# Cutting the three pipeline stages of a state-space scan into parts and issuing the parts of three chunks in turn

## What was changed

F is cut in two: F1 is the load and the norm with its transposes, F2 the projections and the dt chain. S is cut in three: "a" is everything up to the cast of B and C, "b" the diagonal part of a full chunk, "c" the part that uses and updates the state, with `ssd_post` behind it. The loop now issues F1 of chunk `it`, Sa of `it - 2`, C of `it - 1`, Sb of `it - 2`, F2 of `it`, Sc of `it - 2`. No operation is added or taken away. The sample step behind the loop still calls `ssd_chunk` with all its parts.

```diff
-            def ssd_chunk(full, dtm_ap_t, ST_f, ST_b):
+            def ssd_chunk(full, dtm_ap_t, ST_f, ST_b, parts="abc"):
...
+                if "a" in parts:
+                    (av, p1, acs, toe, dec, xdt, xw2, xcb as before)
...
-                if full:
+                if full and "b" in parts:
                     transpose4(xcb, lambda jj: xcb[:, jj * 128:(jj + 1) * 128], BCT, BCT[:, :, :].rearrange("p c t -> p (c t)"))
...
                     K.op("act", lambda e: e.copy(ysum[:], yd[:, :]), r=[yd], w=[ysum])
+                if full and "c" in parts:
                     yo = npf()
...
+                if "c" in parts:
+                    (cs_, STf, STb as before)
...
-            def front(j, xsrc, full):
-                xt = xts[j % 2]
-                K.dma("sp", xt[:], xsrc, w=[xt])
-                norm_T(wk, xt, 0, hT, hT[:, :, :])
+            def front(j, xsrc, full, parts="ab"):
+                if "a" in parts:
+                    xt = xts[j % 2]
+                    K.dma("sp", xt[:], xsrc, w=[xt])
+                    norm_T(wk, xt, 0, hT, hT[:, :, :])
+                if "b" not in parts:
+                    return None, None
...
-            for it in range(len(jl) + 2):
-                if it < len(jl):
-                    stage_F(jl[it])
-                if 1 <= it <= len(jl):
-                    stage_C(jl[it - 1])
-                if it >= 2:
-                    stage_S(jl[it - 2])
+            nj = len(jl)
+            for it in range(nj + 2):
+                if it < nj:
+                    stage_F1(jl[it])
+                if it >= 2:
+                    stage_S(jl[it - 2], "a")
+                if 1 <= it <= nj:
+                    stage_C(jl[it - 1])
+                if it >= 2:
+                    stage_S(jl[it - 2], "b")
+                if it < nj:
+                    stage_F2(jl[it])
+                if it >= 2:
+                    stage_S(jl[it - 2], "c")
```

More of the change, by code:

```diff
@@ L671, in conv_dt @@
                          r=[ps], w=[xc])
-            def ssd_chunk(full, dtm_ap_t, ST_f, ST_b):
[L674 to L689, removed]
-                nbc = 512 if full else 256
-                K.op("act", lambda e: e.copy(xcb[:, 0:nbc], xc[:, 512:512 + nbc]), r=[xc], w=[xcb])
-                if full:
@@ new lines, in ssd_chunk @@
+            def ssd_chunk(full, dtm_ap_t, ST_f, ST_b, parts="abc"):
+                nbc = 512 if full else 256
+                if "a" in parts:
+                    K.op("dve", lambda e: e.tensor_tensor(av[:], dtm_ap_t[:], Aneg[:], ALU.mult), r=[dtm_ap_t, Aneg], w=[av])
+                    p1 = npf()
+                    K.op("pe", lambda e: e.matmul(p1[:, 0:8], onesf[:], av[:], start=True, stop=True), r=[onesf, av], w=[p1])
+                    K.op("pe", lambda e: e.matmul(p1[:, 8:16], tri[:], av[:], start=True, stop=True), r=[tri, av], w=[p1])
+                    K.op("act", lambda e: e.copy(acs[:], p1[:, 8:16]), r=[p1], w=[acs])
+                    K.op("dve", lambda e: e.tensor_tensor(toe[:], p1[:, 0:8], acs[:], ALU.subtract), r=[p1, acs], w=[toe])
+                    K.op("act", lambda e: e.activation(toe[:], toe[:], AF.Exp), r=[toe], w=[toe])
+                    K.op("act", lambda e: e.activation(dec[:], p1[:, 0:8], AF.Exp), r=[p1], w=[dec])
+                    xs3 = xc[:, 0:512].rearrange("p (h d) -> p h d", d=64)
+                    K.op("dve", lambda e: e.tensor_tensor(xdt[:].rearrange("p (h d) -> p h d", d=64), xs3,
+                                                          dtm_ap_t[:].unsqueeze(2).to_broadcast([128, 8, 64]), ALU.mult),
+                         r=[xc, dtm_ap_t], w=[xdt])
+                    K.op("dve", lambda e: e.tensor_tensor(xw2[:].rearrange("p (h d) -> p h d", d=64),
+                                                          xdt[:].rearrange("p (h d) -> p h d", d=64),
+                                                          toe[:].unsqueeze(2).to_broadcast([128, 8, 64]), ALU.mult),
+                         r=[xdt, toe], w=[xw2])
+                    nbc = 512 if full else 256
+                    K.op("act", lambda e: e.copy(xcb[:, 0:nbc], xc[:, 512:512 + nbc]), r=[xc], w=[xcb])
+                if full and "b" in parts:
@@ L734, in ssd_chunk @@
                     K.op("dve", lambda e: e.tensor_tensor(ysum[:], ysum[:], ytmp[:], ALU.add), r=[ysum, ytmp], w=[ysum])
[L735 to L745, removed]
+                if "c" in parts:
+                    cs_ = npf()
+                    for g in range(2):
+                        K.op("pe", lambda e, g=g: e.matmul(cs_[:, g * 256:(g + 1) * 256], xcb[:, g * 128:(g + 1) * 128],
+                                                           xw2[:, g * 256:(g + 1) * 256], start=True, stop=True),
+                             r=[xcb, xw2], w=[cs_])
+                    K.op("dve", lambda e: e.tensor_tensor(ST_f[:].rearrange("p (h d) -> p h d", d=64),
+                                                          ST_f[:].rearrange("p (h d) -> p h d", d=64),
+                                                          dec[:].unsqueeze(2).to_broadcast([128, 8, 64]), ALU.mult),
+                         r=[ST_f, dec], w=[ST_f])
+                    K.op("dve", lambda e: e.tensor_tensor(ST_f[:], ST_f[:], cs_[:, :], ALU.add), r=[ST_f, cs_], w=[ST_f])
+                    K.op("act", lambda e: e.copy(ST_b[:], ST_f[:]), r=[ST_f], w=[ST_b])
             def ssd_post(ysrc, zps, col0):
@@ L801, in bind, with stage_F1, stage_F2 @@
                 dtr, dtm, zs = dtrs_[j % 3], dtms_[j % 3], zss_[j % 3]
-            def stage_F(j):
+            def stage_F1(j):
+                bind(j)
+                front(j, xcat[j * 128:(j + 1) * 128, :], j >= NPRE, parts="a")
+            def stage_F2(j):
                 bind(j)
                 full = j >= NPRE
-                pd, pz = front(j, xcat[j * 128:(j + 1) * 128, :], full)
+                pd, pz = front(j, xcat[j * 128:(j + 1) * 128, :], full, parts="b")
                 pd_ap = pd[:, 0:8]
@@ L817, in stage_C, with stage_S @@
                     K.dma("sp", convp_o, xbc[125:128, :], r=[xbc])
-            def stage_S(j):
+            def stage_S(j, part):
                 bind(j)
                 full = j >= NPRE
-                ssd_chunk(full, dtm, STf, STb)
-                if full:
+                ssd_chunk(full, dtm, STf, STb, parts=part)
+                if full and part == "c":
                     ssd_post(ysum, None, (j - NPRE) * 128)
             jl = list(range(NT)) if not os.environ.get("KFAST") else list(range(46, 52))
-            for it in range(len(jl) + 2):
-                if it < len(jl):
-                    stage_F(jl[it])
-                if 1 <= it <= len(jl):
+            nj = len(jl)
[5 more added lines that the diff above has]
+                if 1 <= it <= nj:
                     stage_C(jl[it - 1])
                 if it >= 2:
-                    stage_S(jl[it - 2])
+                    stage_S(jl[it - 2], "b")
[3 more added lines that the diff above has]
+                    stage_S(jl[it - 2], "c")
             bind(0)
```

## What the kernel has to compute

```python
h = RMSNorm(x);  h @ w_in -> [q | k | v | z | xBC | dt]
xBC = silu(causal depthwise conv of width 4 over xBC);  xs, B, C = split(xBC)
dt = softplus(dt + dt_bias);  a = dt * (-exp(a_log));  a_cs = cumsum(a) in the chunk of 128 positions
y_diag = (C B^T * exp(a_cs_l - a_cs_s), lower triangle) @ (xs * dt)
state  = state * exp(a_cs at the end) + B^T (xs * dt * exp(a_cs at the end - a_cs))
y      = y_diag + exp(a_cs) * (C @ state at the chunk's start) + d_skip * xs
out    = grouped RMSNorm(y * silu(z)) * g_ssm
```

## Baseline

| | before |
|---|---|
| time, median of 2 runs | 4954.37 us (4950.01 to 4958.74) |
| the profiled execution's own time | 4941.84 us |
| its span on the slowest core (core 1) | 4940.5 us |
| busy on that core: TensorE, VectorE, ScalarE, GpSimd | 50%, 31%, 33%, 20% |
| SSD phase on that core | from about 1590 to 3465 us |
| TensorE matmuls, VectorE, ScalarE, GpSimd busy in 1590 to 3465 | 814, 676, 736, 576 us |
| mean granted TensorE clock over the span | 0.68 of 2.4 GHz |

### Its profile

How to read it: one execution, slowest core, us unless ns; L and a number is a source line. 1 busy time by engine, 2 the same in 40 slices (tenths; PEclk the granted TensorE clock), 3 DMA queues, 4 the chain that set the end, 5 groups by cost and what they waited for, 6 DMA issues and landing times.

```text
span 4940.5 us, 51841 instructions; the slowest of 8 cores (4908.7 to 4940.5 us)
## 1 busy us (share of the span) xinstructions
PE 2463.2 (50%) x15110; PEld 1246.6 (25%) x15110; DVE 1513.5 (31%) x2234; ACT 1639.4 (33%) x3234; POOL 981.4 (20%) x755
## 2 busy tenths in 40 slices
PE   0333455656653444444444434443327668585755
PEld 0111233334432222222222211211113223132323
DVE  0100123323322333333333333334213434232342
ACT  0222345545542333333333444443212121121211
POOL 0222111111143333333333322222100001010100
PEclk9656666665655666666666666666558879797876
DMA  9365434200055000000000000000030303122144
GB/s 128 108 95 100 103 86 114 69 19 27 19 169 171 26 22 22 22 22 26 22 22 22 17 13 9 13 9 1 19 113 32 116 24 111 60 87 84 52 147 135
DMA packets 130665, 302.96 MB, mean 61 GB/s; under 512 B 13676, under 2 KB 59628, under 8 KB 128696
## 3 DMA queue, kind: packets, MB, share of 16 engines
q1 hardware_dynamic: 128344, 232.59, 14.5%
q0 software_dynamic: 2048, 67.06, 7.9%
HBM read 312.29 MB, written 87.90 MB: 81 GB/s over the span
## 4 chain that ended last, share of the span: by engine, by line
PE 42%; ACT 16%; DVE 14%; DMA 12%; issue 9%; POOL 4%; ACTq 0%; SPq 0%; DVEq 0%; POOLq 0%
PE pf L309 13%; PE pf L988 5%; PE pf L973 3%; PE pf L466 3%; DMA wup<-wb_up 3%; PE pf L486 3%; ACT t L297 3%; ACT t L294 3%; DVE t L303 3%; DVE STf L740 2%; PE pb L300 2%; PE pb L316 2%; DVE t L683 2%; PE pf L660 2%; PE pf L932 1%
## 5 line engine op out<-in xcount | busy, mean ns | idle before, releaser
L654 POOL TENSOR_TENSOR xw<-t 128x768 bf16<-128x768 f32 (+1 forms) x260 | 555.6, 2165 | 873.3 <-PE pf L664 766.6
L300 PE MATMUL pb<-identb,t 128*128 128x128 bf16 x1072 | 132.1, 301 | 928.2 <-ACT t L297 928.2
L309 PE MATMUL pf<-wz,t 128*128 128x512 bf16 (+2 forms) x1696 | 388.7, 402 | 96.6 <-DVE t L303 96.6
L303 DVE TENSOR_TENSOR t<-pb,cst 128x1024 bf16<-128x1024 bf16 x134 | 164.1, 1225 | 769.6 <-PE pb L300 769.6
L316 PE MATMUL pb<-identb,t 128*128 128x128 bf16 x672 | 99.4, 302 | 546.5 <-ACT t L448 284.0
L300 PEld LDWEIGHTS pb<-identb,t 128*128 128x128 bf16 x1072 | 101.0, 135 | 985.4 <-issue 985.4
L476 DVE TENSOR_TENSOR P<-E,cbf 128x512 bf16<-128x512 bf16 (+1 forms) x674 | 271.5, 405 | 213.5 <-ACT E L474 98.3
L471 ACT ACTIVATE E<-pf,kbias 128x512 bf16<-128x512 f32 x544 | 318.2, 770 | 16.8 <-PE pf L486 15.5
L309 PE MATMUL pf<-wqkv,t 128*128 128x512 bf16 x664 | 271.2, 588 | 50.0 <-DVE t L303 50.0
L978 POOL TENSOR_TENSOR t<-rl 128x512 bf16<-128x512 f32 (+1 forms) x80 | 72.9, 911 | 1079.6 <-PE pf L973 886.7
L973 PE MATMUL pf<-t,wup 128*128 128x512 bf16 (+1 forms) x1280 | 260.2, 371 | 33.7 <-DMA wup<-wb_up 24.9
(11 more groups left out here) (191 smaller groups left out, 4150.0 us busy)
## 6 DMA issues: line engine op xcount, KB each, us to landing
xt<-xcat SPq DMA_DIRECT2D x96, 512.0 KB, 3.6
wup<-wb_up SPq DMA_DIRECT2D x80, 512.0 KB, 3.6
wdn<-wb_down SPq DMA_DIRECT2D x40, 1024.0 KB, 5.2
ckf<-ck SPq DMA_DIRECT2D x64, 256.0 KB, 4.0
cvf<-cv SPq DMA_DIRECT2D x64, 256.0 KB, 3.8
wks<-ck POOLq DMA_DIRECT2D x4, 4088.0 KB, 23.5
wvs<-cv POOLq DMA_DIRECT2D x4, 4088.0 KB, 22.2
wb_up<-w_up POOLq DMA_DIRECT2D x2, 4096.0 KB, 41.9
```

Of the source, the lines that this page charges most:

```text
L300: K.op("pe", lambda e, j=j: e.transpose(p[:, j * 128:(j + 1) * 128], xn[:, j * 128:(j + 1) * 128], identb[:]), r=[xn, identb], w=[p])
L303: K.op("dve", lambda e: e.tensor_tensor(dst_ap, p[:, :].rearrange("p (k t) -> p k t", t=128), g, ALU.mult), r=[p, gcols], w=[dst])
L309: K.op("pe", lambda e, kc=kc: e.matmul(ps[:, 0:ncols], hT_ap[:, kc, :], W[:, kc, col0:col0 + ncols], start=(kc == 0), stop=(kc == 7)), r=[ ...
L654: K.op("pool", lambda e, i=i: e.tensor_tensor(cur[i][:, 0:ncol], src_x[:, 0:ncol], cw[:, i, 0:ncol], ALU.mult), r=[src_x, cw], w=[cur[i]])
```

## Timing with the edit

The kernel now needs 2.4% less time.

The changed kernel takes 4833.51 us, median of 9 runs (4816.79 to 4887.55), beside 4953.46 (8 runs) for the kernel before: a ratio of 0.976, 95% interval 0.9737 to 0.9784. The forecast was 4841. A few runs, 4887.55 here and 5028.57 of the kernel before, take over 1% longer with part of the cores at a lower granted clock, and the ratios and comparisons, unlike the medians, leave such runs out. The profiled execution of the changed kernel takes 4820.72 us, its span on core 4 4819.4.

What follows compares the result with a forecast made beforehand. No engine bounds the SSD phase; a chain through all of them does. 4941.84 - 155 - 5 + 47 = 4829 us for the profiled execution, 12.5 under the median, so 4841; range 4765 to 4940.

Steps and rivals of the forecast that it cites:

- The bound, and that it is a ring through all engines: SSD phase: no engine busy half the time; a chain through all sets the iteration, 23.89 us prefix, 44.82 full.
- Zero to the decay's end, 4.8 us: Prefix, from second xbc copy: mask product slips in and decay waits, or mask product waits and decay follows; 4.8 to 4.9.
- Rival 2: Prefix: neither mask product nor decay waits for GpSimd; 3.1 us, iteration 18.9, 235 gained, time 4761; chance 0.10.
- rival 1: Prefix: GpSimd wins both races, decay ends at 6.5 us, iteration 22.3, 75 gained, time 4921; chance 0.17.
- To the norm, 1.47: Prefix: from the end of state times decay to the next norm, 1.30 us plus a gap of 0.17.
- Norm to convolution, 6.35: Prefix: 5.70 us to where projections started before, plus 0.65 for `av` and two small matmuls.
- Convolution to the second copy, 8.0, from 7.4 to 8.5: Prefix: convolution and projection matmuls in the other order; 7.4 us if TensorE's clock rises early, 8.5 as before.
- GpSimd's products hidden: Prefix: products end 8.2 us after the second copy, convolution starts at 12.6, leaving 4.4 us of cover.
- 47 x 3.3 = 155: Prefix gain in us: 47 iterations, each going from 23.89 to 20.6 us.
- A full iteration 48.2: Full chunks: 48.2 us against 44.82, lock waits costing 3.3; 47 us lost over 14 iterations.
- Rival 3 (the clock stays down): TensorE stays at 1.2 GHz: prefix iteration 23.0 us, full 53.0, time 5022; chance 0.08.
- rival 4 (nothing gained): Prefix: something held hidden closes the ring at 23.9 us, leaving only the 47 lost; time 5001; chance 0.10.

Runs made afterwards that it cites:

- the fourth run: Changed kernel with part c of S issued ahead of F2 in prefix iterations: 4670.53 us, ratio 0.9433 to the kernel before.
- the ninth run: Changed kernel with one small GpSimd copy ahead of the four products of a prefix chunk: 4815.13 us, ratio 0.9720 to the kernel before.
- the last run: Changed kernel with four small GpSimd copies ahead of the four products of a prefix chunk: 4825.08 us, ratio 0.9743 to the kernel before.
- the eighth run: Changed kernel with 42 unused matmuls behind the state's product and 6 behind the transposes in prefix iterations: 4710.27 us in the run that counts.

## Looking back

### Why the prediction was right

- **The bound, and that it is a ring through all engines.** Right: moving the state's update out of it (the fourth run) takes 3.4 us off each iteration, while leaving out products that the convolution doesn't wait for takes nothing off a prefix iteration.
- **Zero to the decay's end, 4.8 us.** Measured 4.81, by the second of the two branches (42 of the 44 prefix iterations of the changed kernel), and 4.86 by the first, which is the usual one of the ninth run. I had no row that told the branches apart; it was luck that both cost the same. The start goes with the outcome: ahead by 0.015 us the decay ran at once, behind by 0.015 it waited. That is what the Trainium skill, "SBUF — State Buffer", section "Who interferes with whom", says: issue order decides. The tiny mask product fits it only in part: 0.12 ahead, in the ninth run, it slipped in, and 0.005 ahead it lost. Rival 2, in which neither waits, happened in one of the 44 iterations, rival 1, in which both do, in none.
- **To the norm, 1.47.** 1.48 (2187.82 to 2189.30).
- **Norm to convolution, 6.35.** 6.62. The term was short by 0.27: I had priced the small fp32 matmuls from rows at 2.4 GHz, and here they meet 1.2 GHz, four steps of 0.21.
- **Convolution to the second copy, 8.0, from 7.4 to 8.5.** 7.57. With the term before, the sum is 20.48 for 20.6. I took the middle of a range that stood for an unknown clock. It was right in size, but I treated it as a price; the last run shows that it is what adapts, within bounds, when the rest of the ring changes. So the agreement of the sum to 0.1 us is partly luck. Two errors, 0.27 too little and 0.43 too much, nearly cancel, and the prefix distance settles at 20.48 us whether the decay ends 4.28, 4.81 or 4.86 behind the copy (tenth run, changed kernel, ninth run): the distance alone does not show an error of half a microsecond in the other terms.
- **GpSimd's products hidden.** Right, released by the copy, done 8.24 behind it for 8.2, and 4.7 us ahead of the convolution for 4.4.
- **47 x 3.3 = 155.** 44 iterations gave 149.4, 3.4 each. The three between the stretches, of which one is an ordinary prefix iteration, gave 14.2; I had 8.3. The tail, which I cost at nothing, takes 104.6 us from the last norm of the phase to the next phase's first before and 105.0 after.
- **A full iteration 48.2.** 47.83, so 39.1 us lost in 13 of them where I had 47 in 14. Its parts: Exps at 16.8 for 17.6, projections at 22.8 for 23.6, second copy at 28.8 for 29.1, decay 10.50 behind it for 10.56, norm 8.52 after. The large fp32 matmuls took 1.96 us at 2.4 GHz for 3.23 in the iteration of the earlier trace rows (L705), which I had allowed for by half. My working has a slip: 10.05 and 0.6 are 10.65, not 10.56, too small to matter. The lock's 3.3 us was tested alone and held (44.44 without).
- **Rival 3 (the clock stays down), rival 4 (nothing gained).** Neither: mean clock 0.67 and 0.68. The 23.0 of rival 3 should have been 22.8 by its own terms (12.6 and 10.2), 5014 in place of 5022.

The sum of it, 4829 for the profiled execution, was 4820.72.

### What to carry to other kernels

Where no engine is half busy and every queue is in order, write the iteration down as a ring, term by term from a timeline, and price a new order by its new ring; what leaves the ring is worth its length each time, and what enters it costs it, except for what a later or earlier rise of TensorE's clock takes back. So check the granted clock along the ring before spending work on a small saving. Then look at what the new order puts side by side: a VectorE instruction of eight elements a partition with its inputs in SBUF took two microseconds beside GpSimd's long products, and one of 512 that reads PSUM was not held up. An order need not be one for all iterations: what gained 3.3% in one kind of iteration cost 0.9% in the other, and one more cut, with projections beside the Exps, turned that too (7.7% in all, with part c moved in the prefix).

### What the hardware showed

- The ring and TensorE's clock fall into step. Saving 0.53 us elsewhere moved the clock's rise from 3.5 to 4.6 us into the run of matmuls, and the run grew by 0.52: 20.45 us an iteration for 20.49. A small saving in such a ring can be lost whole, while a large one (3.4 us with part c moved) was not.
- Delays are taken back in the same way. In the changed kernel one norm came late, 20.77 us behind the one at 2332.65, and the next three were 20.33, 20.41 and 20.44 apart; the iteration in which neither instruction waited (19.05, norms at 1677.13 and 1696.18) was followed by 21.22, 20.85 and 20.67. With the clock at 1.00 throughout (the eighth run) a late norm, 18.31 behind the one at 2256.41, was followed by 18.03, 18.03 and 18.02: nothing was taken back.
- The prefix distances settle at 23.89 (before), 20.48 (changed) and 17.07 us (part c moved), 3.41 apart each time, where the theory priced the moves at 3.3 and 4.0. The full ones settle at 47.78, and at 44.37 with two products left out, again 3.41 apart where the waits that went measure 3.3. With the clock at 1.00 throughout the prefix distance is 18.03, none of these. So an order's gain may come in steps, and the sizes of the single terms are not confirmed by the distances alone. No run here looked for the smallest saving that passes.
- With the clock held at 1.00 by 48 useless matmuls per iteration, the iteration fell from 20.49 to 18.05 us. 23 of them, which left the norm empty, gave nothing.
- ScalarE starts the dt Exp at once behind its table load: the load starts at 2183.49 and takes 1.28, the Exp starts at 2184.78.
